# Gate chain moved into the projections, attention queries scaled by row, and softmax weights turned before they are normalised

## What was changed

- The small tile ZS is projected first. The decay matmuls, the log sigmoids, the running sums and the exponentials of the decays run between the pieces of the other tiles. The GLA keys and queries are projected before the fox tiles, and GpSimd multiplies them by their decays. The GLA block begins with the transposes.
- Fox queries are scaled by their gain as ScalarE evicts them, and not normed there. Their inverse norms, one for each row and head, are made by small matmuls and multiply the scores as VectorE reads them; the running sum that stood there as an addend, constant over a row of the softmax, is left out.
- The softmax weights are turned as they are, by a transpose against the identity. The inverse sums are spread over 64 partitions by a matmul behind the values, and VectorE multiplies the finished output by them.
- ALONE, the number of taps that a convolution tile runs by itself, goes from 15 to 10.

```diff
-Z_ORDER = (ZCA, ZCB, ZCA + 1, ZCB + 1, ZFQ, ZFQ + 1, ZFK, ZFK + 1, ZQ, ZQ + 1, ZK, ZK + 1, ZG, ZG + 1, ZPU, ZPU + 1)
+Z_ORDER = (ZCA, ZCB, ZCA + 1, ZCB + 1, ZK, ZK + 1, ZQ, ZQ + 1, ZFQ, ZFQ + 1, ZFK, ZFK + 1, ZG, ZG + 1, ZPU, ZPU + 1)
+NC = NT - 1 + DEC_B
...
-        filled = lambda tile: (Z_ORDER.index(tile) + 1) * NCH
+        filled = lambda tile: (Z_ORDER.index(tile) + 2) * NCH
+        of_group = lambda tile: filled(tile) - NCH
...
-        TAIL_AT, MEAN_AT, VAR_AT, NORM_AT = SIG_AT[1] + 4, 36, 39, 38
-        fox_norms = [(z, g, n) for z, g in ((ZFQ, m.fqg8[:]), (ZFQ + 1, m.fqg8[:]), (ZFK, m.fkg[:]), (ZFK + 1, m.fkg[:]))
-                     for n in range(NCH)]
+        TAIL_AT, MEAN_AT, VAR_AT, NORM_AT = SIG_AT[1] + 7, 40, 42, 42
+        LA_AT, DECAY_AT = NCH + 1, SIG_AT[1] - 2
+        Q_AT = of_group(ZFQ)
+        fox_norms = [(z, n) for z in (ZFK, ZFK + 1) for n in range(NCH)]
         NN = len(fox_norms)
         PU_AT = filled(ZPU)
         assert NORM_AT >= filled(ZFK + 1) and NORM_AT + NN < ALL and VAR_AT + 1 < PU_AT
-        ALONE = TAPS // 2
+        ALONE = 10
...
+                    if i == 3 + 3:
+                        e.wait_ge(la_s, 1)
+                        for c in range(2):
+                            bp, bs = parts(bsum)
+                            tp, ts_ = parts(tmp)
+                            e.tensor_tensor(tp[:, c], bp[:, c], m.mid[:, c, 0:NT - 1].unsqueeze(2).broadcast_to([P, NT - 1, P]), ALU.subtract)
+                            d = e.tensor_tensor(ts_[:, c], bs[:, c], m.mid[:, c, NT - 1:NC].unsqueeze(2).broadcast_to([P, DEC_B, DEC_L]), ALU.subtract)
+                        d.then_inc(la_d, 1)
+                    if i == 3 + 7:
+                        e.wait_ge(la_e, 3)
+                        e.wait_ge(z_out, filled(ZK + 1))
+                        e.tensor_tensor(KE, KE, tmp, ALU.mult).then_inc(gla_scaled, 1)
+                    if i == 3 + 9:
+                        e.wait_ge(z_out, filled(ZQ + 1))
+                        e.tensor_tensor(QE, QE, la, ALU.mult).then_inc(gla_scaled, 1)
...
+                        if z in (ZFQ, ZFQ + 1):
+                            i = n - Q_AT
+                            if i >= 2:
+                                e.wait_ge(q_ms, i - 1)
+                            e.activation(hsq[:, i % 2, :], here, ACT.Square).then_inc(q_sq, 1)
+                            e.activation(m.Z[:, z, cols(n % NCH)], here, ACT.Copy, scale=m.fqg8[:, 0:1]).then_inc(z_out, 1)
+                        elif z in (ZQ, ZQ + 1):
+                            e.activation(m.Z[:, z, cols(n % NCH)], here, ACT.Copy, scale=HD ** -0.5).then_inc(z_out, 1)
+                        else:
+                            e.copy(m.Z[:, z, cols(n % NCH)], here).then_inc(z_out, 1)
+                    if n == LA_AT:
+                        e.wait_ge(la_x, 6)
+                        e.activation(tmp, la, ACT.Abs)
+                        e.wait_ge(f_x, 1)
+                        e.activation(ft[F4, :], fx[F4, :], ACT.Abs)
+                        e.drain()
+                    if n == LA_AT + 1:
+                        e.activation(tmp, tmp, ACT.Exp, scale=-1.0)
+                        e.activation(ft[F4, :], ft[F4, :], ACT.Exp, scale=-1.0)
+                        e.drain()
+                    if n == LA_AT + 2:
+                        e.activation(tmp, tmp, ACT.Ln, bias=1.0).then_inc(la_t, 1)
+                        e.activation(ft[F4, :], ft[F4, :], ACT.Ln, bias=1.0).then_inc(f_t, 1)
+                    if n == DECAY_AT - 1:
+                        e.wait_ge(la_s, 1)
+                        e.activation(m.e_mid, m.mid, ACT.Exp, scale=1.0 / TAU)
+                        e.activation(m.e_last, m.last, ACT.Exp, scale=1.0 / TAU)
+                        e.activation(m.e_dlm, m.dlm, ACT.Exp, scale=1.0 / TAU).then_inc(la_e, 1)
+                    if n == DECAY_AT:
+                        e.wait_ge(la_d, 1)
+                        e.activation(la, tmp, ACT.Exp, scale=1.0 / TAU).then_inc(la_e, 1)
+                        e.drain()
+                    if n == DECAY_AT + 1:
+                        e.activation(tmp, tmp, ACT.Exp, scale=-1.0 / TAU).then_inc(la_e, 1)
+                    if n == Q_AT + 9:
+                        e.wait_ge(q_ms, 6)
+                        e.activation(qstd[:], ps[:, 0, 0:(NT - 1) * H + 2 * NS], ACT.Sqrt, bias=m.eps[:, :]).then_inc(q_root, 1)
+                    if n % NCH == NCH - 1 and 1 <= n // NCH < NZ - 1:
+                        high_z(n // NCH + 1)
...
+                e.wait_ge(consts, 2)
+                for n in range(2 * NCH):
+                    c = n // NCH
+                    e.wait_ge(la_mm, n + 1)
+                    e.tensor_scalar(la[:, c, cols(n % NCH)], ps[:, n % 4, 0:CH], m.gla_b[:, c:c + 1], None, ALU.add).then_inc(la_x, 1)
+                e.wait_ge(z_out, NCH)
+                e.tensor_scalar(fx[F4, :], fx[F4, :], m.fb[F4, :], None, ALU.add).then_inc(f_x, 1)
+
+                e.wait_ge(la_t, 1)
+                e.scalar_tensor_tensor(out=la, in0=la, scalar=0.0, in1=tmp, op0=ALU.min, op1=ALU.subtract)
+                e.drain()
+                for c in range(2):
+                    e.tensor_tensor_scan(bsum[:, c, :], m.reset[:], la[:, c, :], 0.0, ALU.mult, ALU.add)
+                e.drain()
+                bp, bs = parts(bsum)
+                for src, n0, n1, im, il in ((bp, 0, NT - 1, P // 2 - 1, P - 1), (bs, NT - 1, NC, 1, DEC_L - 1)):
+                    e.tensor_copy(m.mid[:, :, n0:n1], src[:, :, :, im])
+                    e.tensor_copy(m.last[:, :, n0:n1], src[:, :, :, il])
+                e.drain()
+                e.tensor_tensor(m.dlm, m.last, m.mid, ALU.subtract).then_inc(la_s, 1)
+
                 gated(0)
                 for k in range(TAPS - 1, TAPS - 1 - ALONE, -1):
                     tap_alone(k, 0)
+                e.wait_ge(f_t, 1)
+                e.scalar_tensor_tensor(out=fx[F4, :], in0=fx[F4, :], scalar=0.0, in1=ft[F4, :], op0=ALU.min, op1=ALU.subtract)
+                e.drain()
+                e.tensor_tensor_scan(m.CF[F4, 0:SEQ], m.ones[F4, 0:1].broadcast_to([H, SEQ]), fx[F4, 0:SEQ], 0.0, ALU.mult, ALU.add)
...
+                e.wait_ge(q_root, 1)
+                rows = (NT - 1) * H
+                e.reciprocal(m.lft[:, 0:NT - 1, H:2 * H], qstd[:, 0:rows].rearrange("p (t h) -> p t h", h=H))
+                e.reciprocal(qstd[:, rows:], qstd[:, rows:])
+                e.drain()
+                e.tensor_tensor(m.Z[:, ZFQ:ZFQ + 2, SEQ:TOK], m.Z[:, ZFQ:ZFQ + 2, SEQ:TOK],
+                                qstd[:, rows:].rearrange("p (c t) -> p c t", c=2), ALU.mult)
...
+                def decays(n):
+                    if n >= 4:
+                        e.wait_ge(la_x, n - 3)
+                    e.matmul(ps[:, n % 4, 0:CH], m.wa2[:, n // NCH * P:n // NCH * P + P], m.ZS[0:RANK, cols(n % NCH)],
+                             start=True, stop=True).then_inc(la_mm, 1)
+
+                def row_sums(i):
+                    e.wait_ge(q_sq, i + 1)
+                    c, n, x = i // NCH, i % NCH, hsq[:, i % 2]
+                    for t0, w in row_pieces(n):
+                        at, o = H * (t0 // P) + 2 * c, t0 % P
+                        mm = e.matmul(ps[o:o + w, 0, at:at + 2], x[:, t0 - n * CH:t0 - n * CH + w], m.headmean[:, 0:P:HD],
+                                      start=True, stop=True, skip_group_check=True)
+                    if n == NCH - 1:
+                        at = (NT - 1) * H + NS * c
+                        mm = e.matmul(ps[:, 0, at:at + NS], m.headmean[:], x[:, CH - NS:CH], start=True, stop=True, skip_group_check=True)
+                    mm.then_inc(q_ms, 1)
+
                 e.wait_ge(rows_out, 1)
+                e.wait_ge(m.s_param, 16 * m.n_params)
+                e.wait_ge(ht_read, NT)
                 for n in range(ALL):
-                    f, c, b = n // NCH, n % NCH, n % 4
+                    f, c, b = n // NCH - 1, n % NCH, n % 4
+                    if n == LA_AT:
+                        e.wait_ge(z_out, NCH)
+                        e.wait_ge(v_out, NT)
+                        for i in range(4):
+                            decays(i)
+                    if n == LA_AT + 1:
+                        for i in range(4, 2 * NCH):
+                            decays(i)
+                    if 0 <= n - Q_AT - 2 < 6:
+                        row_sums(n - Q_AT - 2)
...
-                e.tensor_tensor(KE, KE, tmp[:], ALU.mult).then_inc(k_ready, 1)
-                e.scalar_tensor_tensor(out=QE, in0=QE, scalar=HD ** -0.5, in1=la[:], op0=ALU.mult, op1=ALU.mult).then_inc(q_ready, 1)
...
+                for t in range(NT):
+                    e.wait_ge(ket_mm, t + 1)
+                    e.tensor_copy(keT[0:rows_of(t), t, :], ps[0:rows_of(t), 4 + t % 2, 0:W]).then_inc(ket_out, 1)
                 e.wait_ge(turn_mm, 1)
+                e.tensor_copy(tailT[:], ps[0:2 * NS, 4, 0:W]).then_inc(turn_out, 1)
+                e.wait_ge(turn_mm, 2)
```

(138 more changed lines are left out.)

35 lines of the change are left out of this document (5 added, 30 removed).

## What the kernel has to compute

```python
h = rms_norm(x, p['norm1_g'])
z = h @ p['w_in']
(g_q, g_k, g_v, g_g, g_a, f_q, f_k, f_v, f_f, c_a, c_b, p_u) = jnp.split(z, IN_SPLITS, axis=-1)
log_alpha = jax.nn.log_sigmoid((g_a @ p['gla_w_a2'] + p['gla_b_a']).astype(F32)) / GLA_TAU
o_gla, gla_state = gla_run(gla_s0, gheads(g_q), gheads(g_k), gheads(g_v), gheads(log_alpha))
o_gla = rms_norm(o_gla.astype(x.dtype), p['gla_norm_g'].reshape(GLA_HEADS, HEAD_DIM)) * jax.nn.silu(gheads(g_g))
...
fq = rms_norm(fheads(f_q), p['fox_q_norm_g'])
fk = rms_norm(fheads(f_k), p['fox_k_norm_g'])
log_f = jax.nn.log_sigmoid((f_f + p['fox_b_f']).astype(F32))
o_fox = fox_run(fq, fk, fv, log_f, fox_past).reshape(bsz, seq_len, GROUP_WIDTH)
...
u = c_a * jax.nn.sigmoid(c_b)
o_conv = jax.nn.silu(layer_norm(causal_dwconv(u_ext, p['conv_w'], p['conv_b']), p['conv_ln_g'], p['conv_ln_b']))
...
mix = jnp.concatenate([o_gla, o_fox, o_conv.astype(x.dtype), o_pool], axis=-1)
x = x + mix @ p['w_out']
x = x + hier_moe(rms_norm(x, p['norm2_g']), ...)
```

## The kernel as it stood

| | |
|---|---|
| median of 3 executions | 1220.96 us (1218.69 to 1224.12) |
| profiled execution: time, span | 1218.77 us, 1216.8 us |
| TensorE matmul busy | 1083.6 us (89%) |
| VectorE busy | 825.7 us (68%) |
| ScalarE busy | 549.4 us (45%) |
| GpSimd busy | 276.0 us (23%) |
| mean granted TensorE clock | 0.924 |

### Its profile

The page is one execution under the profiler, slowest core; times in us unless marked ns, Lnnn a source line. Parts: engine busy times, 40 slices in busy tenths (PEclk is TensorE's granted clock), DMA queues, the critical chain, the costliest instruction groups (busy, mean ns, idle before and its releaser), DMA issues. The chain is left out here.

```text
span 1216.8 us, 17824 instructions
## 1 busy us (share of the span) xinstructions
PE 1083.6 (89%) x6099; PEld 875.8 (72%) x6099; DVE 825.7 (68%) x1067; ACT 549.4 (45%) x672; POOL 276.0 (23%) x206
## 2 busy tenths in 40 slices
PE   5999999898279787888978999579999999999996
PEld 4889999795157444566656887468888888888884
DVE  6706999286855554665535434679988988988983
ACT  4312221321732332433324120157877877877772
POOL 4111222101700000000000000014535545545531
PEclk9999999999568587999998999779999999999998
DMA  6301111201101355555446221299999999876633
GB/s 220 63 18 36 52 44 44 73 1 29 39 3 32 97 156 157 169 168 163 130 138 264 81 92 70 92 360 373 401 314 315 399 396 388 299 215 202 181 112 53
DMA packets 96816, 195.86 MB, mean 161 GB/s; under 512 B 18539, under 2 KB 72144, under 8 KB 84444
## 3 DMA queue, kind: packets, MB, share of 16 engines
q1 hardware_dynamic: 88684, 165.96, 39.1%
q0 software_dynamic: 7776, 27.99, 8.9%
q10 hardware_dynamic: 288, 1.05, 0.2%
HBM read 209.12 MB, written 23.89 MB: 192 GB/s over the span
## 5 line engine op out<-in xcount | busy, mean ns | idle before, releaser
L2234 PE MATMUL ps<-low,hgT_hi 128*128 128x512 f32 x352 | 139.1, 395 | 0.0
L184 PE MATMUL ps<-hT_hi,wz_hi 128*128 128x352 f32 x384 | 128.1, 333 | 0.0
L184 PE MATMUL ps<-hT_lo,wz_hi 128*128 128x352 f32 x384 | 124.8, 325 | 0.0
L184 PE MATMUL ps<-hT_hi,wz_lo 128*128 128x352 f32 x384 | 124.7, 325 | 0.0
L2145 DVE TENSOR_TENSOR low<-wg,wg_hi 128x2048 fp32r<-128x2048 f32 x44 | 100.6, 2286 | 10.8 <-PE ps L2235 9.8
L2024 POOL DMA_INDIRECT out_y_rows<-yo,scol x22 | 55.9, 2542 | 193.1 <-ACT yo L2092 175.0
L471 DVE SCALAR_TENSOR_TENSOR Z<-Z,tapT 128x512 f32<-128x512 f32 (+29 forms) x89 | 97.4, 1135 | 3.3
L2155 DVE TENSOR_TENSOR low<-wu,wu_hi 128x2048 fp32r<-128x2048 f32 x44 | 98.7, 2283 | 0.6 <-ACT wu_hi L2064 0.6
L2165 DVE TENSOR_TENSOR low<-wd,wd_hi 128x2048 fp32r<-128x2048 f32 x42 | 95.6, 2286 | 0.2 <-ACT wd_hi L2070 0.2
L384 ACT COPY Z<-ps 128x352 f32<-128x352 f32 x48 | 21.7, 453 | 153.7 <-PE ps L184 153.7
L1593 POOL DMA_DIRECT2D normed_rows<-h x9 | 4.9, 543 | 365.5 <-DVE h L1656 365.5
(11 more groups left out here) (446 smaller groups left out, 2530.1 us busy)
## 6 DMA issues: line engine op xcount, KB each, us to landing
wg<-in_exp_w_gate SPq DMA_DIRECT2D x44, 1024.0 KB
wu<-in_exp_w_up SPq DMA_DIRECT2D x44, 1024.0 KB
wd<-in_exp_w_down SPq DMA_DIRECT2D x44, 1024.0 KB
kpg<-in_cache_k SPq DMA_DIRECT2D x128, 128.0 KB, 2.0
vpg<-in_cache_v SPq DMA_DIRECT2D x128, 128.0 KB, 2.5
wz<-in_w_in SPq DMA_DIRECT2D x16, 512.0 KB, 4.2
out_y_rows<-x SPq DMA_DIRECT2D x9, 512.0 KB, 2.6
x<-in_x_prompt SPq DMA_DIRECT2D x8, 512.0 KB, 12.0
```

The lines of the kernel that those rows point to most:

```text
L184: i = e.matmul(out, a, b, start=(k == n == 0), stop=(k == len(pairs) - 1 and n == 2))
L2234: e.matmul(ps[:, 2 * b + n, :], rows_hi[:, k, :], low(b, c)[:, k - c * KC // 2, :], start=False, stop=False)
```

## Measured

The kernel now needs 1.7% less time.

The changed kernel takes 1199.84 us (1196.66 to 1201.30, 4 executions) against 1222.54 us for the kernel before in the same comparison. The ratio is 0.983, with a 95% interval of 0.980 to 0.986: faster by 1.7%, 21 us by the ratio, where the prediction had 1182 us and a range that ended at 1198.

What follows compares the result with a forecast made beforehand. It took a serial chain to bound the start of the GLA block and TensorE the projections; 34 + 3 - 5 - 3 + 8 = 37 us less, rounded up a little, gave 1182 us, range 1166 to 1198.

Steps and rivals of the forecast that it cites:

- 2 us more were taken off without a term: Whole kernel: forecast rounded to 1182 us because the transposes may hide better.
- GLA block, with the lead into fox: GLA block: with the serial gate chain taken out, the block was expected 34 us shorter.
- norms end with the projections: Projections: six fewer head norms let VectorE's last work end with TensorE, worth 3 us.
- more TensorE work in the projections: Projections: decay matmuls and row sums, less six norm matmuls, add about 5 us to TensorE.
- wait for the convolution: Projections: GpSimd's added multiplies may slow VectorE, so 3 us of wait were added.
- fox steps: Fox attention: TensorE saves about 20 us, some 7 us of spreading matmuls added; of 13 us, 8 should remain.
- the small work ahead of the first masks: GLA block: about 5 us of small VectorE work falls in front of the first masks.
- The convolution was to end near 235 us: Projections: VectorE's taps start near 120, the convolution's 112 us end near 235, about when TensorE asks for them.
- the 10 assumed: GLA block: 36 transposes with their evictions stay ahead of the scores, some 10 us.
- The rival reading: Convolution, multiplications left out: later start alone makes the wait; wait stays near 10 us, time within 2 us; no chance given.
- The rival that a late pooling would hold the later masks: GLA block, window sums begun later: gain only 3 us or less if sums hold later masks; no chance given.
- The prediction's strongest way to end slower: GpSimd holds VectorE through taps, TensorE stalls some 30 us, clock falls, fox steps lengthen: about 1228 us; slower: chance 0.02.

## Review

### Why the prediction missed its range, with the direction right

The prediction said 1182 us (1166 to 1198) and the kernel took 1199.84. Its sum had five terms, 37 us in all, which would give 1184; 2 us more were taken off without a term. By the two traces the terms came out so.

| term | predicted | measured |
|---|---|---|
| GLA block, with the lead into fox | -34 | -27.7 |
| norms end with the projections (idle time before the GLA block, 4.30 to 0.79) | -3 | -3.5 |
| more TensorE work in the projections (busy time from the start, 276.8 to 284.0) | +5 | +7.2 |
| wait for the convolution | +3 | +10.0 |
| a wait of TensorE for ScalarE in the projections of the kernel before, gone | none | -3.4 |
| fox steps | -8 | -3.6 |

The +7.2 include a slower clock behind the wait for the convolution: 12 matmuls took 6.4 us there and 3.8 us in a run without the wait.

**The main cause of the gain is the chain taken out of the GLA block.** From the block's first matmul to its first score the kernel before took 48.1 us and the changed one 5.0 us, and from there on it had one new wait of 14.3 us for VectorE's first masks; the stretch from the first matmul to the first score of the fox attention got 27.7 us shorter. Turning the softmax weights unscaled, put alone into the kernel before, gave 1218.4 us, a ratio of 0.998 (0.9958 to 1.0001), so at most 5 us of the gain are its. No run had the gate chain moved by itself, so its worth is read from the stretches of the two traces, and the query scaling was not tried alone.

**The step that failed was to price VectorE's work as if GpSimd ran free beside it.** The prediction named this hold for the convolution's taps and gave it 3 us of wait, where 10.0 came. In the GLA block it named none: it put the small work ahead of the first masks at some 5 us, and 15.6 came.

- **The convolution was to end near 235 us, about when TensorE asks for it.** TensorE asked at 240.7, and the convolution ended at 250.6. It started at 122.9, as foreseen (near 120), but took 127.8 us where the kernel before took 111.8. Three things made it longer. The largest, 11.3 us, are the two multiplications on GpSimd: with them left out, 24 taps took 36.3 us instead of 47.6, the wait of 10.0 us vanished, and the kernel took 1188.0 us. With VectorE doing them the wait was 3.4 us and the kernel took 1195.0. Another 3.5 us are the forget gate's combination and scan, 1.25 and 2.28 us, which the sum had left out. And while GpSimd subtracted the decays' middles, two small pieces took some 3 us more: a copy 1.68 instead of 0.18 us, and the first tap 2.57 instead of 1.00. The rest of the convolution took some 2 us less than before. The wait cost more than its 10.0 us: without it the GLA block began 12.1 us earlier, since the granted clock had fallen from 1.00 to 0.50 behind it.
- **Some 5 us of small VectorE work was to stand in front of the first masks.** It took 15.6 us, since the pooling's window sums on GpSimd ran beside it. The kernel before had the same value masks at 2.2 us while GpSimd waited. With the sums begun after the state scan the work took 5.5 us, the wait fell from 14.3 to 4.2 us, and the kernel took 1191.0 us. The term missed by 6 us and not by 10 because 36 transposes took 5.0 us and not the 10 assumed. Some 10 us is what they would take at the rate of the kernel before, 18 in 5.2 us, made after a long idle stretch at a granted clock of 0.50, the lower level of 1.2 GHz; they now follow the projections at 1.00.
- **Of 13 us that TensorE saves in the fox steps, 8 were to remain.** 3.6 remained, and with this part alone 1.6 us, within noise of none. TensorE's busy time there fell from 187.4 to 176.0 us, near what was reckoned. Its waits for VectorE's maxima and for ScalarE's copies grew by 2.7 and 2.4 us, those for the samples' outputs and for key pages by 1.8 us, and the mean granted clock went from 0.90 to 0.88, so that the same scores took 44.6 us instead of 42.4. Even the 3.6 are not sure: from the first fox score to the output projection's first low half, four other traces with the changed kernel's fox steps took 226.5 to 231.2 us, the changed kernel 226.4 and the kernel before 230.0. That more was left of it in the joined change than alone is inside the same spread.

With the two multiplications left out and the window sums begun after the state scan, the kernel took 1179.3 us, 20.5 us less than the changed one. That is the sum of the single gains (11.8 and 8.8). The miss is 17.8 us and the sum had priced 3 us of wait, so GpSimd's work beside VectorE is as large as the whole miss. That the result then lies 3 us from the predicted 1182 is in part luck: by the terms above, the transposes, the norms and the wait for ScalarE came out some 9 us better than the sum had them, the fox steps and the 2 us without a term some 6 us worse. And the run leaves out work that the kernel needs; done by VectorE it has a price too, the 3.4 us of wait.

The Trainium skill, in its page SBUF — State Buffer, section Who interferes with whom, says that VectorE and GpSimd share a pair of SBUF ports under an exclusive lock: whoever issues first has it for its whole instruction, and the other is fully blocked. By the same page of the Trainium skill, VectorE meets it with an instruction that has two SBUF inputs, where GpSimd's reads SBUF, and with one in a 2-port mode. This case's traces agree: a tap with two SBUF inputs took 5.77 us beside a multiplication of 5.72 us, and value masks (one tensor from SBUF, so held only as the Trainium skill's 2-port case) went from 2.17 to 7.11 us beside the sums, while masked copies from PSUM stayed at 0.78 us when the later sums ran beside them.

**The rival reading, that a stretched tap only borrows time from its neighbours and that the late start alone makes the wait, fell:** the start stayed at 123.1 us with the multiplications left out, and the wait was gone. The rival that a late pooling would hold the later masks fell as well: with the sums begun late each mask still took 0.78 us. The prediction's strongest way to end slower had the right mechanism, GpSimd holding VectorE through the taps and the clock falling behind, at three times its size: 30 us of stall where 10 came. Its other half, fox steps 15 us longer, did not come.

### What to carry to other kernels

Before work is given to GpSimd, or moved beside it, charge VectorE with GpSimd's whole time wherever VectorE's instructions read two tensors from SBUF, or are plain copies or products with a scalar in SBUF: two multiplications of 2112 elements cost VectorE 11.3 us that way and 4.7 us done by itself. Look for the hold in the trace that you have: one tap of 2.99 us among taps of 0.75 was there before the change. When a chain is taken out, look at what small work now stands first behind it and what runs beside that work; a single wait that puts the other engine's sums behind the critical pieces gave 8.8 us here. And a rate read from a stretch after long idling, at the lower clock, is not the rate that the same instructions have when they follow busy work: 0.29 us a transpose became 0.14.

### What the runs showed of the hardware

- The hold is complete, and not a sharing of bandwidth: the time that the taps lost (11.3 us) is that of GpSimd's two instructions (5.72 and 5.69 us) within 0.1 us.
- It goes the other way too. In the kernel before, a window sum of 64x136 took GpSimd 2.35 us while VectorE ran its combination of 3.66 us; with the sums begun after the state scan the same one took 0.41 us. The profile's spans on GpSimd are rough, so this is a sign and no measurement of its cost.
- An instruction on VectorE as short as 0.33 us (a value mask of 32x256) took up to 3.0 us when it met a window sum, so a row of many short ones is stretched by the other engine's instruction length and not by its own: eight took 7.11 us instead of 2.17.
- A tile of 128x128 fp32 values turned by a plain transpose is one record on TensorE, and a product with a diagonal two: 144 records and 23.9 us against 288 and 42.2 us for the same tiles.
